# Two-layer hybrid decoder on one core: maxima in spare contraction rows, a later last output chunk, norm factors in the weights

**Profile.** How to read it: one execution, slowest core, us unless ns; L and a number is a source line. 1 busy time by engine, 2 the same in 40 slices (tenths; PEclk the granted TensorE clock), 3 DMA queues, 4 the chain that set the end, 5 groups by cost and what they waited for, 6 DMA issues and landing times.

```text
span 1180.0 us, 14620 instructions
## 1 busy us (share of the span) xinstructions
PE 1146.6 (97%) x5306; PEld 945.6 (80%) x5306; DVE 863.4 (73%) x957; ACT 611.5 (52%) x868; POOL 711.3 (60%) x477
## 2 busy tenths in 40 slices
PE   7999999998999999999999799998999999999998
PEld 6778878877888888888888488887888888888887
DVE  6677878866589667876865778886577768668764
ACT  3448788853444343434433678874364434444440
POOL 5523533534588878788873233334477887888781
PEclk9999999999999999999999899999999999999999
DMA  7221121122424332423043101111343323232221
GB/s 243 76 72 36 40 68 36 36 72 72 142 79 136 107 107 72 143 72 111 32 160 126 37 12 61 37 36 36 114 137 112 103 89 126 90 107 90 72 72 72
DMA packets 88497, 101.44 MB, mean 86 GB/s; under 512 B 3641, under 2 KB 68337, under 8 KB 88433
## 3 DMA queue, kind: packets, MB, share of 16 engines
q1 hardware_dynamic: 88224, 100.37, 26.2%
q10 hardware_dynamic: 208, 0.23, 0.1%
HBM read 98.47 MB, written 2.12 MB: 85 GB/s over the span
## 4 chain that ended last, share of the span: by engine, by line
PE 79%; issue 9%; POOL 6%; DVE 4%; ACT 2%; DMA 0%; POOLq 0%; DVEq 0%; ACTq 0%
PE ps L1642 23%; PE ps L1643 23%; PE ps L1644 23%; POOL w_lo L588 4%; PE ps L2121 2%; POOL fox_sq_lo L595 2%; DVE xn_lo L1154 1%; PE ps L1819 1%; ACT w_hi L688 1%; PE ps L2084 1%; PE ps L2103 0%; PE ps L2106 0%; PE ps L2105 0%; PE ps L2104 0%; DVE rst L1126 0%
## 5 line engine op out<-in xcount | busy, mean ns | idle before, releaser
L632 POOL TENSOR_TENSOR w_lo<-d_raw,w_hi 128x512 fp32r<-128x512 f32 x152 | 237.5, 1587 | 61.2 <-ACT w_hi L882 61.2
L1642 PE MATMUL ps<-xn_hi,w_hi 128*128 128x512 f32 x480 | 193.5, 403 | 1.7 <-DVE xn_lo L1154 1.7
L588 POOL TENSOR_TENSOR w_lo<-stage,w_hi 128x512 fp32r<-128x512 f32 x80 | 119.4, 1524 | 118.6 <-ACT w_hi L688 118.6
L1644 PE MATMUL ps<-xn_hi,w_lo 128*128 128x512 f32 x480 | 188.6, 393 | 0.0
L1643 PE MATMUL ps<-xn_lo,w_hi 128*128 128x512 f32 x480 | 188.3, 392 | 0.0
L882 ACT ACTIVATE w_hi<-d_raw 128x1024 fp32r<-128x1024 f32 x76 | 80.4, 1058 | 115.2 <-PE ps L1644 100.5
L1642 PE MATMUL ps<-w_hi,rows_hi 128*128 128x512 f32 x328 | 127.7, 389 | 0.0
L1643 PE MATMUL ps<-w_lo,rows_hi 128*128 128x512 f32 x328 | 127.6, 389 | 0.0
L1644 PE MATMUL ps<-w_hi,rows_lo 128*128 128x512 f32 x328 | 127.6, 389 | 0.0
L632 POOL TENSOR_TENSOR w_lo<-stage,w_hi 128x512 fp32r<-128x512 f32 x72 | 105.3, 1488 | 25.5 <-ACT w_hi L882 25.5
L632 POOL TENSOR_TENSOR ring_lo<-stage,ring_hi 128x512 fp32r<-128x512 f32 x56 | 88.0, 1601 | 42.1 <-ACT ring_hi L882 42.1
(11 more groups left out here) (258 smaller groups left out, 2727.9 us busy)
## 6 DMA issues: line engine op xcount, KB each, us to landing
stage<-in_w_up SPq DMA_DIRECT2D x32, 1024.0 KB, 5.3
d_raw<-in_w_down SPq DMA_DIRECT2D x64, 512.0 KB, 3.5
stage<-in_w_in_a SPq DMA_DIRECT2D x16, 512.0 KB, 4.5
stage<-in_w_out_a SPq DMA_DIRECT2D x4, 1024.0 KB, 4.9
stage<-in_w_q_b SPq DMA_DIRECT2D x4, 1024.0 KB, 4.9
stage<-in_w_out_b SPq DMA_DIRECT2D x4, 1024.0 KB, 4.8
stage<-in_w_in_a SPq DMA_DIRECT2D x3, 1024.0 KB, 5.7
x_in<-in_x SPq DMA_DIRECT2D x4, 512.0 KB, 5.5
```

The lines of the kernel that those rows point to most:

```text
L588: ins = nc.gpsimd.tensor_tensor(w_lo[:, s, c], stage[:, s, c], w_hi[:, s, c].bitcast(F32), ALU.subtract)
L632: ins = nc.gpsimd.tensor_tensor(lo[:, c], raw[:, c], hi[:, c].bitcast(F32), ALU.subtract)
L1642: mm(out_, st_hi, mv_hi, start=start, stop=False)
L1644: return mm(out_, st_lo, mv_hi, start=False, stop=stop)
```

**Starting point.**

- median of 3 runs: 1179.17 us
- the profiled execution: 1181.87 us, its span 1180.0 us
- PE busy: 1146.6 us (97%)
- DVE / ACT / POOL busy: 863.4 / 611.5 / 711.3 us
- mean granted TensorE clock: 0.991
- chain that ended last: PE 79%, issue 9%, POOL 6%, DVE 4%, ACT 2%
- FoX pipeline, 161 to 184 us: PE / DVE / ACT / POOL: 23.00 / 19.64 / 19.00 / 9.21 of 23 us
- output projection of layer 0, 262 to 283 us: PE: 17.87 of 21 us
- between the layers, 650 to 660 and 660 to 690 us: PE, clock: 5.23 of 10 us at 0.79, 25.39 of 30 us at 0.90

**Computes.**

```python
def _fox_attention(h, w_in, b_f, g_q, g_k, w_out):      # per head, causal
    q, k = rmsnorm(q, g_q), rmsnorm(k, g_k)
    c = cumsum(log_sigmoid(f + b_f))
    s = q @ k.T * scale + c[t] - c[s]                    # masked to s <= t
    o = softmax(s) @ v
    return o @ w_out

def reference(...):
    h = x
    h = h + _fox_attention(_rmsnorm(h, g_attn[0]), ...)
    h = h + _sq_relu_mlp(_rmsnorm(h, g_mlp[0]), w_up[0], w_down[0])
    k_sh, v_sh = _rmsnorm(h, g_kv) @ w_kv                # 2 key/value heads, k normed
    h = h + _swa_sink_attention(_rmsnorm(h, g_attn[1]) @ w_q_b, k_sh, v_sh, sinks, rel_bias, w_out_b)
    h = h + _sq_relu_mlp(_rmsnorm(h, g_mlp[1]), w_up[1], w_down[1])
    return h
```

**Change tried.** Maxima: instead of a diagonal matrix per head (128x512, DVE) and its matmul with ones (4 per head), the kernel keeps a running sum of the maxima in a 128x4 tile, turns it on TensorE with one matmul per head, and writes it as 4 spare rows of the high query operand; the key operand has ones there. The gate's rows move from 0..15 to 16..31 of their halves for that. The first layer's `out_lo` of pairs 0 to 5 goes from DVE to POOL.

Last output chunk: in both layers the last chunk (k = 7) of the first output unit is used after chunk 6 of the second unit, not after its chunk 3.

Norm factors: `g_kv` and `g_attn[1]` go into the weights' rows (ACT for the key/value unit and the first query unit, POOL for the other three query units), so the queries use the same `xn_hi`/`xn_lo` as keys and values; half of the norm's squares and sums and the order of the work after it move too.

```diff
@@ PE: scores and turns
+            def fox_turn(j, e):
+                pe.wait_ge(fox_shift_ready, 2 * j + e + 1)
+                mm(ps[0:TB, SCORE_BANKS[e][0], 0:P], fox_shift[:, e, :], ident_r[:], start=True, stop=True
+                   ).then_inc(fox_shift_turned, 1)
             def fox_scores(j):
-                    pe.wait_ge(fox_diag_ready, 2 * j + e + 1)
+                    pe.wait_ge(fox_rows_ready, 2 * j + e + 1)
                         mm(o, qk_x[:, 1, e, ks], qk_x[:, 0, e, qs], start=False, stop=False)
-                        mm(o, ones_r[:], diag[:, e, qs], start=False, stop=False)
             def fox_step(i, s):
-                proj_pair(i, s, 1, (i, 0))
+                proj_pair(i, s, 1, (i, 0), i - 1)        # fox_turn(i - 1, 0) before its chunk 6
+                fox_turn(i - 1, 1)
                 fox_scores(i - 1)
@@ PE: output projection (layer 0; layer 1 has the last two lines too)
-            out_piece(0, 0, both, range(0, 3))
+            out_piece(0, 0, both, range(0, 2))
             fox_max_scores(PAIRS - 1)
-            out_piece(0, 0, both, range(3, 6))
+            out_piece(0, 0, both, range(2, 5))
+            fox_turn(PAIRS - 1, 0)
+            out_piece(0, 0, both, range(5, 6))
+            fox_turn(PAIRS - 1, 1)
             fox_scores(PAIRS - 1)
             fox_pv(PAIRS - 1)
             out_piece(0, 0, both, range(6, 7))
-            out_piece(0, 1, both, range(0, 4))
+            out_piece(0, 1, both, range(0, 7))
             out_piece(0, 0, both, range(7, 8))
-            out_piece(0, 1, both, range(4, 8))
+            out_piece(0, 1, both, range(7, 8))
@@ DVE: maxima
             def fox_max(j):
-                    V.tensor_tensor(diag[:, e, :].rearrange("p (b n) -> p b n", b=TB),
-                                    ident[:, None, :].to_broadcast([P, TB, P]),
-                                    nm[:, e, :, None].to_broadcast([P, TB, P]), ALU.mult).then_inc(fox_diag_ready, 1)
+                    V.tensor_tensor(fox_shift[:, e, :], fox_shift[:, e, :].bitcast(F32), nm[:, e, :], ALU.add
+                                    ).then_inc(fox_shift_ready, 1)
+                for e in range(2):
+                    dve.wait_ge(fox_shift_turned, 2 * j + e + 1)
+                    rows = slice(64 - 64 * e, 64 - 64 * e + TB)
+                    V.tensor_tensor(qk_hi[rows, 0, e, :].rearrange("p (b n) -> p b n", b=TB),
+                                    ps[0:TB, SCORE_BANKS[e][0], None, 0:P].to_broadcast([TB, TB, P]),
+                                    ident[0:TB, 0:TB, None].to_broadcast([TB, TB, P]), ALU.mult).then_inc(fox_rows_ready, 1)
             def fox_step(i):
-                    out_lo(0, FILL_OUT_A, i - 2)
@@ POOL: after fox_squares(i, 1)
+                    nc.gpsimd.tensor_tensor(one[2], one[0], one[1].bitcast(F32), ALU.subtract).then_inc(xn_ready, 1)
@@ ACT: between the layers
+            def scale_rows(u, gain):
+                for k in range(KC):
+                    c = slice(k * 2 * P, (k + 1) * 2 * P)
+                    ins = nc.scalar.activation(stage[:, u % 2, c], stage[:, u % 2, c], ACT.Identity,
+                                               scale=gains[:, 8 * gain + k:8 * gain + k + 1])
+            scale_rows(U_KV, GAIN_KV)
+            scale_rows(U_Q, GAIN_Q)
...
-            def query_hi(c):
...
+            def split_late(v):
+                if v < PAIRS // 2:
+                    act.wait_ge(query_scaled, v)
@@ POOL: between the layers
+            def scale_query(v):
+                for h in range(2):
+                    ins = nc.gpsimd.tensor_tensor(w, w, g.to_broadcast([P, KC // 2, 2 * P]), ALU.mult)
             low(U_Q, U_Q % 2)
+            scale_query(1)
             low(U_Q + 1, (U_Q + 1) % 2)
+            scale_query(2)
@@ DVE: between the layers
+            for n in range(2):
+                norm_add(2, n, n % 2)
             for name in ("C22 top", "C22 low"):
                 add_last(0, name)
+            for n in range(2, 4):
+                norm_add(2, n, n % 2)
             for n in range(4, KC):
                 add_turned(n)
                 h_lo(FILL_KV, n)
-            for n in range(KC):
+            for n in range(4, KC):
                 norm_add(2, n, n % 2)
-            for c in range(2):
-                h_lo(FILL_Q, c)
             norm_refine(2)
-            for c in range(2, 5):
-                h_lo(FILL_Q, c)
@@ PE: between the layers
-            norm_sum(2)
             def swa_proj(i, sum_before=None, ks=range(KC)):
-                        pe.wait_ge(xn_ready, KC * FILL_Q + k + 1)
+                    if i == 0 and k == 4:
+                        norm_sum(2)
-            swa_proj(0, True, (0, 4))
+            swa_proj(0)
+            swa_proj(1, (0, 6))
...
-            swa_proj(1, False, (1, 2))
-            swa_proj(2, ks=range(4))
+            swa_proj(2, (1, 1), range(6))
```

More of the change, by code:

```diff
@@ L143, in up_landing @@
     return 16 + 25 * layer + 2 * i + j
-FILL_V, FILL_ATTN0, FILL_OUT_A, FILL_MLP0, FILL_KV, FILL_Q, FILL_OUT_B, FILL_MLP1 = range(8)
-GAIN = {FILL_V: 0, FILL_ATTN0: 0, FILL_Q: 1, FILL_MLP0: 2, FILL_MLP1: 3, FILL_KV: 4}
+FILL_V, FILL_ATTN0, FILL_OUT_A, FILL_MLP0, FILL_KV, FILL_OUT_B, FILL_MLP1 = range(7)
+GAIN = {FILL_V: 0, FILL_ATTN0: 0, FILL_MLP0: 2, FILL_MLP1: 3}
+GAIN_Q, GAIN_KV = 1, 4
 C_IDENT, C_BLK, C_OND = 0, 128, 256
@@ L262, in build @@
         pick = at("pick", [64, HEADS], F32, area + 76 * KB)
+        fox_shift = at("fox_shift", [P, 2, TB], F32R, area + 77 * KB)
         ct = at("ct", [P, 4, T], F32, area + 46 * KB)
-        diag = at("diag", [P, 2, T], F32R, area + 46 * KB)
         raw = at("raw", [P, 2, T], F32, area + 70 * KB)
@@ L351, in build @@
         fox_max_ready = sem("fox_max_ready")
-        fox_diag_ready = sem("fox_diag_ready")
+        fox_shift_ready = sem("fox_shift_ready")
+        fox_shift_turned = sem("fox_shift_turned")
+        fox_rows_ready = sem("fox_rows_ready")
         fox_scores_done = sem("fox_scores_done")
@@ L361, in build @@
         hankel_lo_ready = sem("hankel_lo_ready")
-        kv_chunk_used = sem("kv_chunk_used")
         swa_raw_ready = sem("swa_raw_ready")
@@ L404, in build @@
         block_done = sem("block_done")
+        rows_scaled = sem("rows_scaled")
+        query_scaled = sem("query_scaled")
         mlp_turned = sem("mlp_turned")
@@ L446, in rows_raw, with ROOT @@
             return views[name]
+        def ROOT(m):
+            return (rst[:, 1, :] if m == 0 else q_rst[:]), (3 if m == 1 else 1), int(m == 1)
         KV_RING = [(ring_hi[:, h, :], ring_lo[:, h, :]) for h in range(2)]
         SCORE_BANKS = ((2, 3, 4), (5, 6, 7))
+        C_ROW = 16
         TURN_BANKS = (2, 3, 0, 1, 6, 3, 0, 7)
@@ L492, in _ @@
                     sp.wait_ge(wf_zero, 2)
-                    sp.dma_start(bf[0:HEADS, :], b_f[0].rearrange("(h o) -> h o", o=1)).then_inc(wf_landed, 16)
-                    sp.dma_start(wf[:, :, 0:HEADS], w_in[:, :, 3 * D:3 * D + HEADS]).then_inc(wf_landed, 16)
+                    sp.dma_start(bf[C_ROW:C_ROW + HEADS, :], b_f[0].rearrange("(h o) -> h o", o=1)).then_inc(wf_landed, 16)
+                    sp.dma_start(wf[:, :, C_ROW:C_ROW + HEADS], w_in[:, :, 3 * D:3 * D + HEADS]).then_inc(wf_landed, 16)
             def load_pair(i, s):
@@ L619, in fox_step @@
                 fox_squares(i, 1)
+                if not (isinstance(i, int) and i < 2):
+                    pool.wait_ge(xn_hi_ready, KC * FILL_OUT_A + i - 1)
+                    one = [t[:, bass.ds(i - 2, 1), :].rearrange("p a n -> p (a n)") for t in (o_t, o_hi[0], o_lo[0])]
+                    nc.gpsimd.tensor_tensor(one[2], one[0], one[1].bitcast(F32), ALU.subtract).then_inc(xn_ready, 1)
             fox_step(1, 0)
@@ L645, in _ @@
             ins.then_inc(w_lo_ready, 1)
+            def scale_query(v):
+                u = U_Q + v
+                pool.wait_ge(landed[u % 2], 16 * land_count(landing(u)))
+                for h in range(2):
+                    w = stage[:, u % 2, HALF * h:HALF * h + HALF].rearrange("p (k n) -> p k n", k=KC // 2)
+                    g = gains[:, 8 * GAIN_Q + KC // 2 * h:8 * GAIN_Q + KC // 2 * h + KC // 2, None]
+                    ins = nc.gpsimd.tensor_tensor(w, w, g.to_broadcast([P, KC // 2, 2 * P]), ALU.mult)
+                ins.then_inc(query_scaled, 1)
             low(U_Q, U_Q % 2)
+            scale_query(1)
             low(U_Q + 1, (U_Q + 1) % 2)
+            scale_query(2)
             def hankel_low(j):
@@ L671, in _ @@
                     low(U_Q + 2, (U_Q + 2) % 2)
+                    scale_query(3)
                 else:
@@ L727, in h_hi @@
                 dst = xn_hi[:, bass.ds(c, 1), :].rearrange("p a n -> p (a n)")
-                nc.scalar.activation(dst, src, ACT.Identity,
-                                     scale=gains[:, bass.ds(8 * GAIN[fill] + c, 1)]).then_inc(xn_hi_ready, 1)
+                if fill == FILL_KV:
+                    nc.scalar.activation(dst, src, ACT.Copy).then_inc(xn_hi_ready, 1)
```

(131 more changed lines are left out.)

**Estimate beforehand.** The prediction took TensorE, level with a ring through ACT and POOL, to bound attention, and preparation chains to bound the other places. Sum: 1179.2 - 4 + 8.2 - 6 = 1177.4 us; predicted 1177 us, range 1169 to 1186 us.

**After the run.** Slower: a run takes 0.55% more time than it did.

The changed kernel took 1188.28 us (median of 13 runs, 1186.53 to 1190.25); the kernel before 1181.42 us (13 runs, the three of the table above among them). The ratio is 1.0055, 95% interval 1.0045 to 1.0066: 0.0055 x 1181.42 = 6.5 us slower.

What follows compares the result with a forecast made beforehand.

Steps and rivals of the forecast that it cites:

- attention 4 us less: First layer's attention: spare rows replacing diagonal matmuls save 0.5 us a step over seven pipelined steps, 4 us with the last pair.
- output projections 8.2 us more: Output projections of both layers: the later last chunk starts the third unit's rounding 4.1 us later, 8.2 us more over both.
- the stretch between the layers 6 us less: Between the layers: no refilled inputs, no 4.5 us TensorE wait, clock need not fall; POOL's scaling adds; about 6 us less.
- half of TensorE's saving: First layer's attention: of 1.0 us TensorE saving for each of seven pipelined steps, 0.5 us a step was taken.
- a ring through ACT and POOL: First layer's attention: TensorE runs level with this loop, which the change does not shorten, except that VectorE's diagonals stop disturbing POOL.
- the chain behind these waits: Between the layers: the norm, the second query unit's rounding and remainder, and key and query norms stay; POOL's scaling adds.
- The prediction's slower case: POOL's scaling cuts the gain between layers to 1 us, attention's ring gives nothing: 1186.4 us; chance of slower 0.18.

**Why the prediction was wrong.**

The prediction was 1177 us, within 1169 to 1186 us: attention 4 us less, output projections 8.2 us more, the stretch between the layers 6 us less, beside 1179.2 us before. Measured were 1188.28 us, 6.5 us slower than the kernel before; 2.2 us of the distance to the prediction is the kernel before itself, which measured 1181.42 us beside the changed one.

**Main cause of the slowdown: the last chunk of the first output unit is used three chunks later.** The slot of its weights is free only then, so ACT's rounding (1.93 us) and POOL's remainder (6.30 us) of the third unit start later, while TensorE's own work ends no later. With this alone in the kernel before, the time rose by 9.0 us (ratio 1.0076, 1.0053 to 1.0099); with the chunk put back in the changed kernel, the time fell by 9.8 us, to 1178.58 us, 3.3 us faster than before. TensorE's wait at this place went from 3.1 to 7.2 us in both layers, 8 us in all. The prediction had 8.2 us here, by six matmuls of 0.23 us for each of three chunks, and was right in mechanism and size.

**Attention: right in the sum, in part by luck.** The prediction took half of TensorE's saving, 0.5 us a step and 4 us in all, because TensorE waits on a ring through ACT and POOL that the change shortens only by no longer disturbing POOL. The maxima as spare rows alone made the kernel 3.9 us faster (0.9967, 0.9954 to 0.9980), 0.64 us a step in the traces. POOL's remainder of a weight unit did get shorter, 5.0 to 5.1 us where it took 5.9 to 6.5 us while VectorE wrote diagonals, and in five of seven steps TensorE is still released by POOL (its matmul starts 0.05 to 0.06 us after POOL's remainder of the squares ends). In the other two POOL is done 1.45 us earlier, and TensorE waits about 1 us for VectorE's sum of the maxima and for the turned rows, a way there and back that the prediction did not price. Those steps take 23.0 us and the others about 22.0 us, where the steps took 22.8 to 23.3 us before: the half is an average of steps that gained more and steps that gained nothing.

**Between the layers: this is the step that failed.** It said "about 6 us less", counting the 4.5 us wait before the norm's sum and the clock's fall after it, with POOL's scaling as one deduction. The wait did go, and the granted clock of 640 to 700 us rose from 0.91 to 0.94, but the norm factors alone left the time as it was (0.9997, 0.9984 to 1.0011). The waiting had only moved. TensorE's waits here that differ came to 7.4 us before (4.5 for the norm's sum, 2.0 for a square on ACT, 0.9 before the first maxima's scores) and to 8.0 us with the norm factors alone (3.2 for the second query unit's remainder, 3.4 before the first maxima's scores, 1.4 before the second pair's). The prediction named the chain behind these waits as one that stays, and took the gain all the same. What the runs show of that chain:

- In ACT's order of work the second query unit's rounding stood behind the squares of keys and first queries, 15 us after POOL had scaled the unit. TensorE, now early, stood 3.2 us for that remainder. With the rounding moved ahead of the norm's root, the first maxima's scores came 4.1 us sooner after the norm's sum, and the kernel with the norm factors alone came to 2.2 us under the kernel before (0.9981, 0.9966 to 0.9995).
- POOL's scaling of the query weights runs beside VectorE's operations and stretches them. Without it (and so without that part of the computation) the same kernel came to 5.7 us under before (0.9952, 0.9935 to 0.9969), 3.4 us lower, give or take 2.6 us; the rows read show 1.9 us of that.
- Four of the norm's eight additions were moved into what looked like idle time of VectorE. There, beside POOL's remainder of the first query unit, two of them took 3.3 us instead of 1.5 us, and the last turned blocks came later. This was read from the trace; no run tested it alone.

The prediction's slower case, a gain of 1 us between the layers and none in attention, gave 1186.4 us. It priced this stretch nearly right, and the range, which closed at 1186 us, allowed for nothing worse. Had the stretch been taken at 0, the sum would have been 1179.2 - 4 + 8.2 = 1183.4 us, and beside 1181.42 us it would have been 1185.6 us. Of the 2.7 us left to the measured 1188.28 us, 0.8 us are the late chunk's 9.0 us in place of 8.2 us; the rest no run places. The three parts timed alone add up to 4.7 us, the whole change to 6.5 us (5.3 to 7.8), and the parts' own intervals of 1.5 to 2.7 us cover that.

**What to carry to other kernels.**

When a slot of weights is refilled from its last use, the last use sets the start of the next unit's preparation: put it as early as its input allows, and price a move by how much later the refill starts, not by whether TensorE's order looks fuller. A wait of the busiest engine is worth its length only if the chain behind the next wait gets shorter by as much; follow that chain from engine to engine, and see what stands ahead of the next needed instruction in each one's order. A new exchange between engines, such as the turn of the maxima, is a new wait: see in which steps it ends last. Work moved onto POOL, or onto VectorE while POOL runs, is to be priced with both running.

**What the runs showed of the hardware.**

POOL and VectorE slow each other here when both read SBUF. VectorE's addition of two SBUF tensors of 128x512 took 3.31 / 2 = 1.65 us beside POOL's remainder and 3.08 / 4 = 0.77 us without it; POOL's remainder of a unit in the pipelined steps took 5.93 to 6.50 us with the diagonals beside it and 5.02 to 5.10 us without. The Trainium skill, "SBUF — State Buffer", section "Who interferes with whom", says that a VectorE instruction with two SBUF inputs contends with a GpSimd instruction that reads SBUF. These rows agree with that.

After the wait of 7.2 us in front of the third unit, TensorE's next matmuls began 0.42 us apart (282.48 and 282.90 us) where 0.23 us is usual: from 282 to 285 us the granted clock was 0.50, the lower level of 1.2 instead of 2.4 GHz. After waits of 3.1 us it fell in one trace and not in another: from 283 to 305 us the granted clock was 0.92 in the kernel before and 1.00 in the changed kernel with the chunk put back.
